# Order of ScalarE's sines, weight splits and first token squares, and of three early loads, in a transformer block on 8 cores

## The chip, the cores and the metric

The kernel runs on the 8 cores of one Trainium2 chip, with no traffic between the cores. Each core has a TensorE (PE in the rows), a VectorE (DVE), a ScalarE (ACT), a GpSimd (POOL) and a SyncE (SP), which here only issues loads. The metric is the device time of the slowest core, in microseconds (us); a verdict compares runs on the same chip.

## The reference

One layer of an encoder block, on 1024 tokens of width 1024, in float32:

```
h   = RMSNorm(x)
z   = h @ W_in            # columns: q | k | v, c_q | c_kv | k_rope, gate_A | gate_B
y_A = window attention(q, k, v)        # ALiBi by positions, sinks, QK-norm
y_B = latent attention(c_q, c_kv, k_rope)   # rotary part: cos, sin of position * inv_freq
m   = sigmoid(gate_A) * (y_A @ W_a) + sigmoid(gate_B) * (y_B @ W_b)
x   = x + m @ W_out
x   = x + relu(RMSNorm(x) @ W_ff1)^2 @ W_ff2
```

Each core computes the output of 128 tokens of its own. For latent attention it needs keys and values of all 1024 tokens, so it computes these itself, in 8 token tiles of 128, its own tile first (tile 0).

## The kernel before, in words

Every engine has a program written out by hand; what one engine needs from another it awaits on a semaphore. So the order of the calls in each engine's block is the order in which the engine works, and an instruction that waits holds up all those behind it.

Weights come in "units" of 128x1024 float32 (512 KB) by SyncE's queue, in the order in which `unit_load` is called. TensorE multiplies in a reduced format, so each weight is split into a high and a low part and three products are taken. `split_hi(u)` on ScalarE (line 698) writes the high part of unit u, `split_lo(u)` on VectorE (lines 1408 and 1413) the low part from the raw unit and the high part. Units 0 to 7 are the first products (q, k, v and c_q of the own tokens, `qkc_unit`), 8 and 9 the second step of the query of latent attention (`uq_unit`, 128x768), 10 to 25 the gates.

Four pieces of work run beside these in the first 45 us:

- `z_tile(n)` on TensorE makes the compressed key of token tile n from the transposed tokens xT. ScalarE reads it (`z_read`, `z_squares`). Tile 1 also supplies the 64 tokens before the own ones (`halo_high`).
- `angles()` on GpSimd (lines 583 to 603) waits for two small loads, the positions and a table of constants (`small_loads`), and computes the angles of the rotary embedding; `sines()` on ScalarE (lines 764 to 767) takes their sine and cosine; `rope_tables()` on GpSimd (lines 606 to 622) multiplies these with the gains.
- `x_square(n)` on ScalarE (line 704) sums the squares of the tokens of tile n as they lie (`x_nat`, a load of 512 KB by `x_nat_load`); its semaphore `x_squared` lets `token_scales(n)` on GpSimd begin and lets SyncE load the next but one such tile.
- The chain of a token tile, for tile 0 first: `kv_tile(0)` on TensorE, once the first products have been read out (`q_read` on VectorE, which also waits for the sines, since it overwrites the angles; `cq_read` and `kva_read` on ScalarE), then `k_square(0)` on ScalarE, and on VectorE `v_read(0)` (waits for `cx_scale` of `token_scales(0)`), `rotate_key(0)` (waits for `c_to_x` of `token_scales(0)` and for the rotary tables) and `key_sum(0)`, in this order. Then `key_scales(0)` on GpSimd (lines 654 to 657; its first instruction, line 656, writes `k_ms`), and so on from tile to tile, GpSimd's program being `angles, rope_tables, token_scales(0), key_scales(0), token_scales(1), key_scales(1), token_scales(2)` and so on.

Behind that come the eight heads of latent attention, the branches, the output and the feed-forward part, from about 107 us to the end.

Of the kernel before, what the change touches and what calls it, by code (L numbers as in the profile page):

```python
# [101 lines left out]
def build(nc, t):  # L102
    with ExitStack() as ctx:
# [322 lines left out]
        def unit_source(u):  # L426
            for first, name in ((U_FF2, "w2"), (U_FF1, "w1"), (U_OUT, "wo"), (U_B, "wb"), (U_A, "wa"),
                                (U_GATE, "wg"), (U_UQ, "wuq"), (U_QKC, "wq")):
                if u >= first:
                    return t[name][u - first]  # L430
# [11 lines left out]
        def unit_width(u):  # L442
            return B_HEADS * QK if U_UQ <= u < U_GATE else W

        def unit_gain(u):

            if u < U_UQ:
                g = G_MIX + u
            elif u < U_GATE:
                g = G_CQ + u - U_UQ  # L450
            elif u < U_A:
                g = G_MIX + (u - U_GATE) % KD
            elif U_FF1 <= u < U_FF2:
                g = G_MLP + (u - U_FF1) % KD
            else:
                return None
            return cols[:, g:g + 1]
# [25 lines left out]
        @block.sync  # L483
        def _(sp):
            def unit_load(u):
                s = SLOT[u]
                if BEFORE[u] is not None:
                    sp.wait_ge(unit_used, BEFORE[u] + 1)
                elif s >= LATE_SLOTS - H_SLOTS:
                    sp.wait_ge(s_done, 1)  # L490
                elif s >= LATE_SLOTS - H_SLOTS - K_SLOTS:
                    sp.wait_ge(kT_done, T)
                elif s >= EARLY_SLOTS:
                    sp.wait_ge(sa_done, 2)
                sp.dma_start(raw[s][:, 0:unit_width(u)], unit_source(u)).then_inc(raw_landed[s], 16)

            def x_load(n):
                if n >= 3:
                    sp.wait_ge(z_done, n - 2)
                if n in (3, 4):  # L500
                    sp.wait_ge(hT_ready, n - 1)
                sp.dma_start(xT[n % 3][:, :, :], t["x_all"][n]).then_inc(xt_landed[n % 3], 16)

            def x_nat_load(n):
                if n >= 2:
                    sp.wait_ge(x_squared, n - 1)
                sp.dma_start(x_nat[n % 2][:, :], t["x_tokens"][n]).then_inc(x_nat_landed[n % 2], 16)

            def first_load(i):
                k = slice(4 * i, 4 * i + 4)  # L510
                w = slice(0, 4 * CR) if i else slice(4 * CR, KD * CR + N_COLS_PADDED)
                sp.dma_start(w_first[:, w], t[("w_first", "w_second")[i]]).then_inc(wckv_landed[i], 16)
                sp.dma_start(xT[0][:, k, :], t["x_first"][i]).then_inc(x0_landed[i], 16)

            def small_loads():
                sp.dma_start(small[:, :], t["small"]).then_inc(small_in, 16)
                sp.dma_start(pos_i[:, :], t["pos_cols"]).then_inc(pos_in, 16)

            def key_positions_load():
                sp.dma_start(pos_key_i[:, :], t["pos_keys"].partition_broadcast(P)).then_inc(key_pos_in, 16)  # L520

            def wkv_load():
                sp.dma_start(wkv_raw[:, :], t["w_ukv"]).then_inc(wkv_landed, 16)

            def mask_loads():
                for dst, src in ((kaT[A_DIM:A_DIM + 2, :, :], "mask_a"), (qaT[A_DIM:A_DIM + 2, :, :], "q_half"),
                                 (qT[QK:QK + 2, :, :], "q_half"), (kT[QK:QK + 2, :, :], "mask_b")):
                    sp.dma_start(dst, t[src]).then_inc(mask_in, 16)

            def bias_load():  # L530
                sp.dma_start(gate[:, :], t["b_gate"].partition_broadcast(P)).then_inc(bias_in, 16)

            def own_load():
                sp.wait_ge(s_done, B_HEADS)
                sp.dma_start(x_own[:, :], t["x_own"]).then_inc(x_own_in, 16)

            def store(i):
                sp.wait_ge(out_ready, i + 1)
                sp.dma_start(t["out"][:, OUT_PARTS[i]], x_own[:, OUT_PARTS[i]]).then_inc(out_written, 16)

            first_load(0)
            first_load(1)
            x_load(1)
            small_loads()
            x_load(2)
            for u in range(U_QKC, U_UQ):
                unit_load(u)
                if u == 3:
                    key_positions_load()
            wkv_load()  # L550
            x_nat_load(0)
            unit_load(8)
            unit_load(9)
            x_nat_load(1)
            unit_load(10)
            unit_load(11)
            mask_loads()
            for n in range(3, T):
                x_load(n)
                unit_load(2 * n + 6)  # L560
                x_nat_load(n - 1)
                unit_load(2 * n + 7)
                if n == 5:
                    bias_load()
            x_nat_load(T - 1)
            for u in range(2 * T + 6, N_UNITS):
                if u == U_A + LATE_SLOTS:
                    own_load()
                unit_load(u)
            for i in range(len(OUT_PARTS)):  # L570
                store(i)
            sp.wait_ge(out_written, 16 * len(OUT_PARTS))
# [112 lines left out]
        def _(act):  # L685
            def split_hi(u):

                s, w = SLOT[u], unit_width(u)
                if u == 0:
                    act.wait_ge(wckv_landed[0], 16)  # L690
                act.wait_ge(raw_landed[s], 16 * LOADS[u])
                if u >= HI_RING:
                    act.wait_ge(unit_used, u - HI_RING + 1)
                g = unit_gain(u)
                start = HALF if u == 0 else 0
                if u == 0:
                    act.activation(w_hi[0][:, 0:HALF], raw[s][:, 0:HALF], ACT.Copy, scale=g).then_inc(first_half_hi, 1)
                act.activation(w_hi[u % HI_RING][:, start:w], raw[s][:, start:w], ACT.Copy, scale=1.0 if g is None else g  # L698
                               ).then_inc(hi_done, 1)

            def x_square(n):

                act.wait_ge(x_nat_landed[n % 2], 16 * (n // 2 + 1))
                act.activation(x_nat[n % 2][:, :], x_nat[n % 2][:, :], ACT.Square, accum_out=x_ss[:, n:n + 1]
                               ).then_inc(x_squared, 1)
# [58 lines left out]
            def sines():  # L764
                act.wait_ge(angle_ready, 2)
                act.activation(sin_t[:, :, :], ang[3][:, :, :], ACT.Sin).then_inc(rope_ready, 1)
                act.activation(cos_t[:, :, :], ang[4][:, :, :], ACT.Sin).then_inc(rope_ready, 1)

            def wkv_high():
                act.wait_ge(wkv_landed, 16)  # L770
                act.activation(wkv_hi[:, :], wkv_raw[:, :], ACT.Copy, scale=cols[:, G_CKV:G_CKV + 1]).then_inc(wkv_hi_done, 1)

            def cq_read():
                act.wait_ge(unit_used, U_UQ)
                act.activation(cq_nat[:, :], PS[:, 5, 256:512], ACT.Copy).then_inc(cq_copied, 1)
# [160 lines left out]
            ckvT_high(1)  # L936
            split_hi(4)
            split_hi(5)
            sines()
            split_hi(6)  # L940
            split_hi(7)
            wkv_high()
            x_square(0)
            split_hi(8)
            cq_read()
            kva_read()
# [968 lines left out]
```

## Time and profile before

| | us |
|---|---|
| time, median of 3 runs | 264.25 (263.15 to 264.75) |
| time of the profiled execution | 264.12 |
| its span (slowest core, core 3) | 262.3 |
| spans of the 8 cores | 258.4 to 262.3 |
| busy in the span: PE, DVE, ACT, POOL | 248.7, 213.4, 199.5, 73.1 |

The page and every view are of core 3 unless another core is named; times in views count from the span's start. The rest of 264.12 less 262.3, 1.82 us, lies outside the span. The busy share of an engine is an average over stages that have different limits: TensorE is busy 95% of the span, but from 27 to 45 us it is busy 14.27 of 18 us, at a mean granted clock of 0.81, and 1.00 is full speed. GpSimd works only in the first 94 us.

### The profile page before, as it was taken

How to read it: one execution, taken by the hardware profiler on the slowest of the kernel's cores; microseconds unless marked ns; L12 is line 12 of the kernel's file. 1: busy time of each engine (PE TensorE's matmuls, PEld its weight loads, DVE VectorE, ACT ScalarE, POOL GpSimd, SP SyncE). 2: the span in 40 equal slices, each digit the busy share in tenths (PEclk: the TensorE clock that was granted, in tenths of full speed). 3: DMA queues.
4: the chain of work that ended last, by engine and by line, in shares of the span. 5: the costliest groups of instructions: out<-in, count | busy, mean ns of one | idle time of the engine just before them, and what ended most of it. 6: DMA issues, size and time to landing. Idle time of an engine off the chain costs nothing.

```text
span 262.3 us, 3761 instructions; the slowest of 8 cores (258.4 to 262.3 us)
## 1 busy us (share of the span) xinstructions
PE 248.7 (95%) x1300; PEld 206.2 (79%) x1300; DVE 213.4 (81%) x286; ACT 199.5 (76%) x291; POOL 73.1 (28%) x116
## 2 busy tenths in 40 slices
PE   7899599999999999999999989999999999999995
PEld 6778378887798887579999768788788888888883
DVE  1466368996899699898785999996999898998982
ACT  3284659799798968677758567799999999778760
POOL 0299864899888663000000000000000000000000
PEclk9999779999999999999999999999999999999999
DMA  6999996899949967299133599999999999999302
GB/s 165 292 335 335 323 325 250 257 283 307 314 153 298 339 216 252 66 292 322 44 82 126 183 269 271 334 311 367 335 345 319 339 325 331 339 317 331 129 1 80
DMA packets 19491, 67.56 MB, mean 258 GB/s; under 512 B 2440, under 2 KB 2954, under 8 KB 19342
## 3 DMA queue, kind: packets, MB, share of 16 engines
q1 hardware_dynamic: 19312, 67.32, 80.0%
q8 instruction: 10, 0.16, 0.3%
q14 instruction: 9, 0.07, 0.1%
q10 hardware_dynamic: 160, 0.00, 0.0%
HBM read 66.78 MB, written 0.52 MB: 257 GB/s over the span
## 4 chain that ended last, share of the span: by engine, by line
PE 56%; POOL 20%; DVE 10%; issue 5%; ACT 4%; DMA 3%; SPq 1%; DVEq 0%; POOLq 0%; ACTq 0%
PE PS L1046 39%; PE PS L1055 6%; PE PS L1246 5%; PE PS L1230 4%; POOL k_scale L578 4%; DMA pos_i<-in_pos_cols 3%; ACT w_hi L698 3%; DVE w_lo L1413 2%; POOL ang L599 2%; POOL ang L600 2%; DVE w_lo L1411 2%; POOL c_to_x L647 1%; POOL k_ms L656 1%; POOL cx_scale L578 1%; POOL cx_ms L640 1%
## 5 line engine op out<-in xcount | busy, mean ns | idle before, releaser
L1413 DVE SCALAR_TENSOR_TENSOR w_lo<-raw,w_first,w_hi 128x1024 fp32r<-128x1024 f32 (+1 forms) x57 | 71.0, 1279 | 11.8 <-ACT w_hi L698 11.6
L698 ACT ACTIVATE w_hi<-raw,w_first 128x1024 fp32r<-128x1024 f32 (+2 forms) x58 | 64.0, 1127 | 6.1 <-PE PS L1046 2.3
L1411 DVE TENSOR_TENSOR w_lo<-raw,w_hi 128x1024 fp32r<-128x1024 f32 x48 | 57.5, 1221 | 4.8 <-ACT w_hi L698 2.3
L698 ACT ACTIVATE w_hi<-raw 128x1024 fp32r<-128x1024 f32 x48 | 50.0, 1058 | 10.1 <-PE PS L1046 10.1
L1075 PE MATMUL PS<-w_first,xT 128*128 128x160 f32 x128 | 20.6, 316 | 1.7 <-DMA xT<-in_x_first 1.2
L1046 PE MATMUL PS<-w_hi,hT_hi 128*128 128x512 f32 (+1 forms) x56 | 18.8, 430 | 3.2 <-ACT w_hi L698 3.1
L1075 PEld LDWEIGHTS PS<-w_first,xT 128*128 128x128 f32 x128 | 19.0, 202 | 2.6 <-DVE w_first L1427 1.8
L1046 PE MATMUL PS<-w_lo,x2T_hi 128*128 128x512 f32 x64 | 20.0, 393 | 0.4 <-DVE w_lo L1413 0.4
L1046 PE MATMUL PS<-w_hi,x2T_hi 128*128 128x512 f32 x64 | 20.2, 397 | 0.0
L1046 PE MATMUL PS<-w_hi,uT_hi 128*128 128x512 f32 x64 | 19.8, 390 | 0.0
L1046 PE MATMUL PS<-w_hi,x2T_lo 128*128 128x512 f32 x64 | 19.8, 390 | 0.0
L1046 PE MATMUL PS<-w_lo,uT_hi 128*128 128x512 f32 x64 | 19.7, 389 | 0.0
L1046 PE MATMUL PS<-w_hi,uT_lo 128*128 128x512 f32 x64 | 19.7, 389 | 0.0
L1046 PE MATMUL PS<-w_lo,hT_hi 128*128 128x512 f32 (+1 forms) x56 | 17.7, 408 | 0.5 <-DVE w_lo L1408 0.4
L1046 PE MATMUL PS<-w_hi,hT_lo 128*128 128x512 f32 (+1 forms) x56 | 16.5, 389 | 0.0
L1246 PEld LDWEIGHTS PS<-v_nat,pT 128*128 128x128 f32 x128 | 15.4, 192 | 1.3 <-ACT pT L875 0.7
L1246 PE MATMUL PS<-v_nat,pT 128*128 128x64 f32 x128 | 15.3, 272 | 0.0
L1046 PEld LDWEIGHTS PS<-w_lo,x2T_hi 128*128 128x128 f32 x64 | 11.8, 188 | 3.5 <-DVE w_lo L1413 1.2
L868 ACT ACTIVATE probs<-PS,b_bias,qb_scale 128x1024 f32<-128x1024 f32 x8 | 9.7, 1207 | 6.0 <-DVE b_bias L1610 5.8
L1046 PEld LDWEIGHTS PS<-w_hi,x2T_lo 128*128 128x128 f32 x64 | 12.0, 188 | 2.6
L1046 PEld LDWEIGHTS PS<-w_lo,uT_hi 128*128 128x128 f32 x64 | 12.0, 188 | 2.5
L1046 PEld LDWEIGHTS PS<-w_hi,uT_lo 128*128 128x128 f32 x64 | 12.0, 188 | 2.5
(244 smaller groups left out, 504.4 us busy)
## 6 DMA issues: line engine op xcount, KB each, us to landing
raw<-in_w SPq DMA_DIRECT2D x64, 512.0 KB, 8.2
raw<-in_wg SPq DMA_DIRECT2D x16, 512.0 KB, 11.6
raw<-in_wq SPq DMA_DIRECT2D x8, 512.0 KB, 12.6
x_nat<-in_x_tokens SPq DMA_DIRECT2D x8, 512.0 KB, 9.9
raw<-in_wo SPq DMA_DIRECT2D x8, 512.0 KB, 8.8
xT<-in_x_all SPq DMA_DIRECT2D x7, 512.0 KB, 12.3
raw<-in_wa SPq DMA_DIRECT2D x4, 512.0 KB, 10.8
raw<-in_wb SPq DMA_DIRECT2D x4, 512.0 KB, 4.4
```

Source lines behind the costliest of these rows:

```text
L578: return pool.tensor_tensor(out, in_, minus_half[0:in_.shape[0], 0:in_.shape[1]], ALU.pow)
L599: then(pool.tensor_scalar(part, turns, pi_part, None, ALU.mult))
L600: then(pool.tensor_tensor(red, angle if pi_part == PI_A else red, part, ALU.subtract))
L698: act.activation(w_hi[u % HI_RING][:, start:w], raw[s][:, start:w], ACT.Copy, scale=1.0 if g is None else g).then_inc(hi_done, 1)
L868: act.activation(probs[h % 2][:, :], pair(s_pair(h)), ACT.Exp, bias=b_bias[:, h:h + 1], scale=qb_scale[:, h:h + 1], accum_out=b_sum[:, h:h ...
L1046: ins = pe.matmul(out, sides[low_side], w[:, c], start=first and n == 0, stop=last and n == 2)
L1055: ins = pe.transpose(out_of(i), tile, ident[0:k, 0:k])
L1075: ins = pe.matmul(PS[:, z_bank(n), 0:CR], xT[n % 3][:, k, :], w_ckv[k], start=k == 0, stop=k == KD - 1)
L1230: ins = pe.matmul(out, q, k[:, c], start=i == 0, stop=i == len(products) - 1)
L1246: ins = pe.matmul(PS[:, 6, h * V_DIM:(h + 1) * V_DIM], pT[h % 2][:, k, :], v_nat[:, k, h * V_DIM:(h + 1) * V_DIM], start=k == 0, stop=k == ...
L1411: dve.tensor_tensor(w_lo[s][:, 0:w], raw[s][:, 0:w], hi, ALU.subtract).then_inc(unit_ready, 1)
L1413: dve.scalar_tensor_tensor(out=w_lo[s][:, 0:w], in0=raw[s][:, 0:w], scalar=g, in1=hi, op0=ALU.mult, op1=ALU.subtract).then_inc(unit_ready, 1)
```

## The change

ScalarE's call of the two sines moves behind the splits of units 6 and 7, the split of the key and value weight (`wkv_high`) and the squares of tile 0. In SyncE's queue the two loads of constants (108 KB and 4.5 KB) move ahead of the load of xT of tile 1 (512 KB). No instruction is added or taken away.

```diff
@@ SyncE
             first_load(0)
             first_load(1)
+            small_loads()
             x_load(1)
-            small_loads()
             x_load(2)
@@ ScalarE
             ckvT_high(1)
             split_hi(4)
             split_hi(5)
-            sines()
             split_hi(6)
             split_hi(7)
             wkv_high()
             x_square(0)
+            sines()
             split_hi(8)
             cq_read()
             kva_read()
```

ScalarE before, from the splits of units 4 and 5 to the first read-out of the first products:

```order
L698 ACTIVATE w_hi<-raw,w_first 128x1024 x2
L766 ACTIVATE sin_t<-ang 128x144
L767 ACTIVATE cos_t<-ang 128x144
L698 ACTIVATE w_hi<-raw,w_first 128x1024 x2
L771 ACTIVATE wkv_hi<-wkv_raw,w_first 128x1024
L704 ACTIVATE x_nat,x_ss<-x_nat 128x1024
L698 ACTIVATE w_hi<-raw,w_first 128x768
L775 ACTIVATE cq_nat<-PS 128x256
```

The same place in the changed kernel:

```order
L698 ACTIVATE w_hi<-raw,w_first 128x1024 x4
L771 ACTIVATE wkv_hi<-wkv_raw,w_first 128x1024
L704 ACTIVATE x_nat,x_ss<-x_nat 128x1024
L766 ACTIVATE sin_t<-ang 128x144
L767 ACTIVATE cos_t<-ang 128x144
L698 ACTIVATE w_hi<-raw,w_first 128x768
L775 ACTIVATE cq_nat<-PS 128x256
```

The sines now stand behind four more instructions, each of which waits for a load of its own, and directly ahead of the split of unit 8.

SyncE's queue, as the difference of the two orders:

```order
 L512 DMA w_first<-in_w_second 128x640
 L513 DMA xT<-in_x_first 128x512
-L502 DMA xT<-in_x_all 128x1024
 L516 DMA small<-in_small 128x216
 L517 DMA pos_i<-in_pos_cols 128x9
-L502 DMA xT<-in_x_all 128x1024
+L502 DMA xT<-in_x_all 128x1024 x2
 L495 DMA raw<-in_wq 128x1024 x4
```

Constants and positions are now the fifth and sixth load instead of the sixth and seventh. Everything from xT of tile 2 on has the same loads ahead of it as before. The programs of TensorE, VectorE and GpSimd are the same in both.

## Rows read from the trace of the kernel before

**Rows 1.** The cores (span in us, mean granted TensorE clock).

```profile
core 0: 260.9 us, clock 0.985
...
core 3: 262.3 us, clock 0.986
core 4: 258.4 us, clock 1.000
```

**Rows 2.** The chain that ended last in order of time, core 3 (start us, us, what).

```profile
3.51 7.62 DMA pos_i<-in_pos_cols
```

**Rows 3.** ScalarE's timeline, core 3 (start us, us, line, operation, [idle before <- releaser]).

```profile
21.53 1.15 ACT L698 ACTIVATE w_hi<-raw,w_first 128x1024 fp32r<-128x1024 f32 x1 [1.27 <-DMA raw<-in_wq]
...
28.75 0.32 ACT L766 ACTIVATE sin_t<-ang 128x144 f32<-128x144 f32 x1 [4.76 <-POOL ang L603]
28.98 0.31 ACT L767 ACTIVATE cos_t<-ang 128x144 f32<-128x144 f32 x1
29.20 2.17 ACT L698 ACTIVATE w_hi<-raw,w_first 128x1024 fp32r<-128x1024 f32 x2
...
32.31 1.04 ACT L704 ACTIVATE x_nat<-x_nat 128x1024 f32<-128x1024 f32 x1
...
37.21 0.38 ACT L775 ACTIVATE cq_nat<-PS 128x256 f32<-128x256 f32 x1 [2.94 <-PE PS L1046]
```

**Rows 4.** TensorE's timeline, core 3.

```profile
10.76 2.44 PE L1075 MATMUL PS<-w_first,xT 128*128 128x160 f32 x16 [0.55 <-DMA xT<-in_x_all]
...
30.38 1.43 PE L1046 MATMUL PS<-w_hi,hT_hi 128*128 128x512 f32 x3 [3.13 <-ACT w_hi L698]
...
38.16 0.47 PE L1098 MATMUL PS<-wkv_hi,ckvT_hi 128*128 128x512 f32 x1
```

**Rows 5.** Windows view of TensorE, core 3 (stretch, us, busy, PEclk, DMA share, GB/s).

```profile
30.00:36.00 6.00, 5.57 (x14) 0.50 1.02 340
```

**Rows 6.** GpSimd's timeline, core 3.

```profile
29.43 0.45 POOL L618 TENSOR_TENSOR cos_k<-cos_t,small 128x128 f32<-128x128 f32 x1 [0.16 <-ACT cos_t L767]
...
30.67 1.46 POOL L621 TENSOR_TENSOR sin_k<-sin_t,small 128x128 f32<-128x128 f32 x1
32.21 1.09 POOL L618 TENSOR_TENSOR cos_q<-cos_t,small 128x16 f32<-128x16 f32 x1
33.25 1.23 POOL L619 TENSOR_TENSOR cos_q<-cos_t,small 128x16 f32<-128x16 f32 x1
34.45 0.23 POOL L620 TENSOR_TENSOR sin_q<-sin_t,minus_gain 128x16 f32<-128x16 f32 x1
...
36.15 0.73 POOL L578 TENSOR_TENSOR cx_scale<-cx_ms,minus_half 128x2 f32<-128x2 f32 x1
36.98 0.34 POOL L647 TENSOR_SCALAR c_to_x<-cx_ms,cx_scale 128x1 f32<-128x1 f32 x1
...
42.50 1.16 POOL L656 TENSOR_SCALAR k_ms<-k_ss,r_ms 128x8 f32<-128x8 f32 x1 [4.72 <-DVE k_ss L1520]
```

**Rows 7.** VectorE's timeline, core 3.

```profile
30.36 2.85 DVE L1413 SCALAR_TENSOR_TENSOR w_lo<-raw,w_first,w_hi 128x1024 fp32r<-128x1024 f32 x2 [4.93 <-ACT w_hi L698]
33.13 1.27 DVE L1441 SCALAR_TENSOR_TENSOR wkv_lo<-wkv_raw,w_first,wkv_hi 128x1024 fp32r<-128x1024 f32 x1
...
40.30 0.75 DVE L1525 TENSOR_SCALAR v_nat<-PS,cx_scale 128x512 f32<-128x512 f32 x1
...
41.64 0.68 DVE L1520 TENSOR_REDUCE k_ss<-k_sq 128x8 f32<-128x512 f32 x1
```

**Rows 8.** SyncE's timeline, core 0: the token load of tile 0 is issued.

```profile
12.03 1.44 SPq L507 DMA_DIRECT2D x_nat<-in_x_tokens  x1
```

**Rows 9.** DMA issues of core 0 at 12.04 us (KB, us to landing).

```profile
x_nat<-in_x_tokens SPq DMA_DIRECT2D x1, 512.0 KB, 18.7
```

**Rows 10.** GpSimd's timeline, core 0.

```profile
40.90 1.16 POOL L656 TENSOR_SCALAR k_ms<-k_ss,r_ms 128x8 f32<-128x8 f32 x1 [3.45 <-DVE k_ss L1520]
```

**Rows 11.** GpSimd's timeline, core 4.

```profile
38.39 1.29 POOL L656 TENSOR_SCALAR k_ms<-k_ss,r_ms 128x8 f32<-128x8 f32 x1 [1.45 <-DVE k_ss L1520]
```

## The prediction, on record before the changed kernel ran

> **What bounds the kernel now.** I read the cores first [rows 1]: the slowest, core 3, has a span of 262.3 us, and the profiled time is 264.12, so 1.82 us lie outside; 264.12 is 0.13 under the median of 264.25. Then the chain of waits. It begins with the positions, issued at 3.51 and landed 7.62 us later, at 11.13 [rows 2], and from there runs through GpSimd's angles, so I went to ScalarE's timeline. ScalarE stood idle for 4.76 us in front of the sines, until GpSimd had the angles [rows 3]. The splits of units 6 and 7 sat behind that wait, from 29.20 on, and so TensorE stood still for 3.13 us [rows 4] and ran the two units at a granted clock of 0.50, which is 1.2 GHz [rows 5]. The first products are read out at 37.21 [rows 3], and 5.29 us later GpSimd gets its first key mean square, `k_ms` of tile 0, at 42.50, after 4.72 us of idle time [rows 6]. From there on, the path goes from tile to tile through GpSimd.
>
> That start is what the end hangs on. On three cores I set span against it: core 3, 262.3 less 42.50; core 0, 260.9 less 40.90; core 4, 258.4 less 38.39 [rows 1, 6, 10, 11]. The rest is 219.8, 220.0 and 220.0. A microsecond at this point is one at the end, although core 4 got its sines earlier by chance and kept the full clock throughout (1.000). So I cost the change by what it does to this one start, on the core where it is latest.
>
> **Part 1, sines later.** Units 6 and 7 had landed when the sines were done: their two splits follow without a wait of their own [rows 3]. Released from GpSimd, TensorE loses its 3.13 us of idle time [rows 4]. Its clock should then still be at 2.4 GHz for the two units. It needed until 37.2 for them from 30.38, 6.8 us, at half speed; at full speed that is 3.4. The first products are then complete by 37.2 - 3.1 - 3.4, about 30.7, or earlier. Alone, that would be worth 6.5 us.
>
> It can't all arrive, since the sines now wait for something else: `x_square(0)` needs tokens that land late. On core 0 they are issued at 12.03 and land 18.7 us later, at 30.73 [rows 8, 9]. The square takes 1.04, the two sines 0.54 (28.75 to 29.29), the hand-over about 0.05 [rows 3]: the sines end at 32.35. On core 3 before, they ended at 29.29. This is the new wait. Behind it on ScalarE stand the split of unit 8 and the read-outs; on VectorE `q_read`; on GpSimd the rotary tables and `token_scales(0)`, which had been hidden under the 4.72 us of idle time [rows 6]. That cover is now used up.
>
> From the end of the sines to `k_ms` I have three bounds:
>
> - Over GpSimd, spacing as before. The tables start at 29.43 and `c_to_x` is done at 37.32 [rows 6], 8.0 after the sines. `cx_scale` is done at 36.88, `v_read(0)` takes from 40.30 to 40.96, then the rotation until 41.64, and `key_sum(0)` and hand-over until 42.50 [rows 6, 7]. With `v_read` at 36.88: 36.88 + 0.66 + 0.68 + 0.86 = 39.1, 9.8 after the sines.
> - Over GpSimd without its neighbour's hold. Three table instructions took 1.46, 1.09 and 1.23 us, while their like took 0.45 and 0.23 [rows 6]. They lie where VectorE's splits run, at 30.36 (two in 2.85 us) and 33.13 (1.27) [rows 7]. Excess: 1.01 + 0.86 + 1.00 = 2.9. Without it the spacing is 6.9.
> - Over ScalarE and TensorE: the split of unit 8 is three quarters of a 128x1024 one (2.17 for two [rows 3]), about 0.9, then the 5.29 from read-out to `k_ms`: 6.2.
>
> In the new order VectorE has finished units 6, 7 and the key weight before the tables start; beside them are the splits of units 8 and 9 alone, each three quarters as long. I take two holds instead of three, of 0.75 us: 6.9 + 1.5 = 8.4, and 8.2 because the second may miss. Thus `k_ms` on core 0 at 32.35 + 8.2 = 40.55, its span 40.55 + 220.0 = 260.55, and the time 262.4.
>
> What holds GpSimd is also a matter of a rule in the Trainium skill ("SBUF — State Buffer", section "Who interferes with whom"): a VectorE instruction with two inputs in SBUF and a GpSimd instruction that reads SBUF exclude each other for the whole instruction, and whoever comes first keeps the ports. By that rule only the splits of units 8 and 9 count here, and `q_read`, whose input is in PSUM, costs GpSimd nothing: the sum stays at 262.4. A plain transfer of the old spacing of 9.8, which knows no such rule, would give 264.0.
>
> **Part 2, constants first.** Positions land earlier, at most by the time of one 512 KB load, 1.5 us at 340 GB/s [rows 5]. Angles then end earlier, which nobody sees: ScalarE reaches the sines only after the tokens have landed, and before that the angles were ready at 28.7 without the move. Worth nothing here. xT of tile 1 now comes behind 112.5 KB more, 0.3 us at the same rate (and two issues of SyncE later), and TensorE was waiting for it (0.55) [rows 4]. ScalarE absorbs that: it waits 1.27 for the load of unit 4 [rows 3], and what lies ahead of that load in the queue has not changed. Cost 0, at most 0.3. SyncE's next token load, which waits for `x_squared`, is issued up to 3 us sooner; it has no wait to remove on the path, cost nothing.
>
> **Sum.** 264.12 less 262.4 is 1.7. Cores with an earlier landing gain more (core 3 was 1.6 later at `k_ms` than core 0), but the slowest counts. Taking into account that the landing on the slowest core varies, I say **262.3 us**, 0.7% under the median.
>
> **Rivals.**
>
> - *As fast as core 4* (chance 0.30). If GpSimd meets one hold or none and the tokens land by 30.0 on all cores, `k_ms` is at 30.0 + 1.63 + 7.2 = 38.8, the span 258.8, the time 260.6. For it: core 4 shows that 258.4 is reachable. Against: one late core of eight is enough.
> - *A new wait eats it all* (0.14). The spacing stays 9.8: core 0 at 42.15, span 262.15, time 264.0. For it: GpSimd is known to be held three times on this stretch. Against: VectorE's long splits are gone from it.
> - *Slower* (0.07). ScalarE's whole queue hangs on one 512 KB load that nothing waited for before. It decides from a landing of 42.50 - 9.8 - 1.63 = 31.1 on with the old spacing, or 32.7 with mine. If it lands at 33.0, the spacing being 9.8, `k_ms` is at 44.4 and the time 266.3, 0.8% slower. Against: 18.7 us is already the long side of the queue.
> - *TensorE starts the tile chain at half clock* (0.09). It is done at 30.7 and starts again on the transposes of c_q near 34, an idle gap as long as the 3.13 us before which its clock fell. At 1.2 GHz each of the 6 products of `kv_tile(0)` takes 0.47 [rows 4] instead of about half, 1.4 more, and the path over TensorE becomes 7.6, still under 8.2; the query products behind it add 2 us to `kv_tile(1)`. If 1 us of that shows, the time is 263.3. By the Trainium skill ("TensorE: Matmul & The Clock Gate", "HAM oscillation — how this bites in real kernels") waits between bursts of products make the next burst start throttled, which speaks against a change that turns one gap into a later one.
>
> The forecast itself keeps 0.40.
>
> **Range and chances.** What a measurement of this kernel can tell from no change is about 1%, 2.6 us: under 261.6 is faster, over 266.9 slower. Forecast: 261.0 to 263.7. With the first rival on the one side and the other three on the other, 8 in 10 lie between 260.1 and 264.5. Faster by over 1%: 0.27 of the first rival and 0.07 from the forecast's lower part, 0.34. Slower: 0.04 of the third rival. Within: 0.62.
>
> **What would show it.** In the changed profile: no idle time of ScalarE on angles; TensorE through units 6 and 7 before 31 at 1.00; ScalarE idle in front of line 704 on the DMA of `x_nat`, until 28.5 to 31; sines within 1.7 us after; `k_ss` no longer preceding a GpSimd wait of 4.7 but of about 2; `k_ms` 8.2 us behind the sines (6.9 to 9.8); 220 us from there to the end. If the rest is not 220, or if VectorE's `v_read(0)` waits for TensorE instead of `cx_scale`, the reasoning is wrong.

## The result, and the profile after

The changed kernel takes 264.91 us (median of 20 runs), the kernel before 264.06 (20 runs beside them). The ratio is 1.0034, with a 95% interval of 1.0019 to 1.0048: **slower by 0.3%**, where I had said 262.3 and 0.7% faster. The profiled execution took 264.47 us and its slowest core, core 7, has a span of 262.7 us, against 262.3 [rows 1]. In some executions, with the change and without it, the cores of one die, or of both, show a lower clock and the time is 5 to 11% longer; the ratios, and the times of the experiments below, are of the other executions.

Cores of the changed kernel, three of eight:

```profile
core 4: 262.4 us, clock 0.993
core 5: 260.4 us, clock 0.993
core 7: 262.7 us, clock 0.985
```

ScalarE's timeline on core 7 answers to [rows 3]:

```profile
27.38 1.16 ACT L771 ACTIVATE wkv_hi<-wkv_raw,w_first 128x1024 fp32r<-128x1024 f32 x1 [0.48 <-DMA wkv_raw<-in_w_ukv]
30.36 1.06 ACT L704 ACTIVATE x_nat<-x_nat 128x1024 f32<-128x1024 f32 x1 [1.82 <-DMA x_nat<-in_x_tokens]
31.32 0.19 ACT L704 ACTIVATION_READ_ACCUMULATOR x_nat<-x_nat 128x1 f32 x1
31.41 0.31 ACT L766 ACTIVATE sin_t<-ang 128x144 f32<-128x144 f32 x1
31.63 0.31 ACT L767 ACTIVATE cos_t<-ang 128x144 f32<-128x144 f32 x1
...
32.70 0.39 ACT L775 ACTIVATE cq_nat<-PS 128x256 f32<-128x256 f32 x1
```

The wait for the angles (4.76 us) is gone. In its place ScalarE waits for the tokens of tile 0, 1.82 us, and the sines end at 31.94. The first products are read at 32.70 instead of 37.21. TensorE shows the gain of which the change speaks; two of its windows (stretch, us, busy, PEclk, DMA share, GB/s), against a clock of 0.50 in [rows 5]:

```profile
28.00:30.00 2.00, 2.00 (x11) 1.00 0.92 255
30.00:32.00 2.00, 2.00 (x12) 1.00 0.95 347
```

The last three products of unit 7, in TensorE's timeline, take 0.74 us together, and they end at 32.66:

```profile
31.92 0.74 PE L1046 MATMUL PS<-w_hi,hT_lo 128*128 128x512 f32 x3
```

GpSimd's timeline on core 7 shows the gain arriving and being spent:

```profile
32.08 0.46 POOL L618 TENSOR_TENSOR cos_k<-cos_t,small 128x128 f32<-128x128 f32 x1 [3.51 <-ACT cos_t L767]
...
33.86 0.82 POOL L618 TENSOR_TENSOR cos_q<-cos_t,small 128x16 f32<-128x16 f32 x1
...
35.01 0.95 POOL L621 TENSOR_TENSOR sin_q<-sin_t,small 128x16 f32<-128x16 f32 x1
...
40.21 2.28 POOL L656 TENSOR_SCALAR k_ms<-k_ss,r_ms 128x8 f32<-128x8 f32 x1 [1.34 <-DVE k_ss L1520]
42.57 1.65 POOL L578 TENSOR_TENSOR k_scale<-k_ms,minus_half 128x8 f32<-128x8 f32 x1
...
46.06 1.79 POOL L578 TENSOR_TENSOR cx_scale<-cx_ms,minus_half 128x2 f32<-128x2 f32 x1
...
51.41 0.24 POOL L640 TENSOR_SCALAR cx_ms<-x_ss 128x1 f32<-128x1 f32 x1 [0.52 <-ACT x_nat L704]
...
58.86 0.37 POOL L656 TENSOR_SCALAR k_ms<-k_ss,r_ms 128x8 f32<-128x8 f32 x1
```

`k_ms` of tile 0 starts at 40.21, 2.3 us earlier than on the slowest core before [rows 6]. The third one, of tile 2, starts at 58.86. For the kernel before, core 3, the same places in GpSimd's timeline, as far as they are not in [rows 6]:

```profile
47.23 0.73 POOL L578 TENSOR_TENSOR cx_scale<-cx_ms,minus_half 128x2 f32<-128x2 f32 x1
48.06 0.79 POOL L647 TENSOR_SCALAR c_to_x<-cx_ms,cx_scale 128x1 f32<-128x1 f32 x1
...
51.60 0.74 POOL L640 TENSOR_SCALAR cx_ms<-x_ss 128x1 f32<-128x1 f32 x1
...
58.95 0.37 POOL L656 TENSOR_SCALAR k_ms<-k_ss,r_ms 128x8 f32<-128x8 f32 x1
```

From the first to the third `k_ms`, core 3 before took 16.45 us and core 7 after 18.65. So between these two slowest cores 2.3 us were won up to the first, and 2.2 lost up to the third. Where they went: `k_ms` of tile 0 takes 2.28 instead of 1.16 (+1.12), `cx_scale` of tile 1 takes 1.79 instead of 0.73 (+1.06), GpSimd waits 0.52 for the squares of tile 2; the `c_to_x` behind it is 0.45 shorter (0.34 for 0.79). That is 2.25, against 2.20 measured. VectorE's timelines say what ran beside. After, core 7:

```profile
39.35 0.68 DVE L1520 TENSOR_REDUCE k_ss<-k_sq 128x8 f32<-128x512 f32 x1
39.95 2.47 DVE L1413 SCALAR_TENSOR_TENSOR w_lo<-raw,w_first,w_hi 128x1024 fp32r<-128x1024 f32 x2
...
45.99 1.28 DVE L1413 SCALAR_TENSOR_TENSOR w_lo<-raw,w_first,w_hi 128x1024 fp32r<-128x1024 f32 x1
```

Before, core 3:

```profile
42.24 1.27 DVE L1413 SCALAR_TENSOR_TENSOR w_lo<-raw,w_first,w_hi 128x1024 fp32r<-128x1024 f32 x1
43.91 1.28 DVE L1413 SCALAR_TENSOR_TENSOR w_lo<-raw,w_first,w_hi 128x1024 fp32r<-128x1024 f32 x1 [0.40 <-ACT w_hi L698]
...
47.36 1.28 DVE L1413 SCALAR_TENSOR_TENSOR w_lo<-raw,w_first,w_hi 128x1024 fp32r<-128x1024 f32 x1
```

Before, the low parts of units 10 and 11 were 0.40 us apart, because the high part of unit 11 was not ready; `k_ms`, begun at 42.50, 0.26 us into the first, ended at 43.66, in that gap. After, ScalarE is ahead of VectorE, the two run back to back from 39.95 to 42.42, and `k_ms`, begun at 40.21, ends at 42.49, behind both. The split of unit 12 started 0.13 us behind `cx_scale` before (47.36 and 47.23) and 0.07 us ahead of it after (45.99 and 46.06). Before, it held the next instruction, `c_to_x`, instead (0.79 for 0.34).

On seven of the eight cores after, `k_ms` is held in this way. Core 5 shows that the total counts, and not `k_ms` alone; VectorE and GpSimd there:

```profile
38.20 2.62 DVE L1413 SCALAR_TENSOR_TENSOR w_lo<-raw,w_first,w_hi 128x1024 fp32r<-128x1024 f32 x2
```

```profile
38.45 1.16 POOL L656 TENSOR_SCALAR k_ms<-k_ss,r_ms 128x8 f32<-128x8 f32 x1 [1.34 <-DVE k_ss L1520]
39.70 2.63 POOL L578 TENSOR_TENSOR k_scale<-k_ms,minus_half 128x8 f32<-128x8 f32 x1
```

Its two splits take 0.15 us longer together than the 2.47 of the other cores. `k_ms` gets in between them (1.16), and the second holds `k_scale` instead (2.63 for 1.65): 3.79 for the two against 3.93 on core 7. From its first `k_ms` to the end 221.9 us pass, hardly less than elsewhere.

I call this the hold theory: the gain is real up to `k_ms` of tile 0, and GpSimd, which is on the path from there on, loses it because VectorE's two-input splits now run beside its instructions in another phase. Rivals: the later load of xT of tile 1 costs the time (loads theory); ScalarE's wait at the halo copies is the loss (in front of the split of unit 13 it stands idle for 5.88 us on core 7 after, for 1.90 on core 3 before); or a load binds the stretch behind `k_ms`.

### The profile page after: what moved, and what is told of

Its sections match the earlier page's. It is cut to its first block, busy times and chain, and to the rows that moved or that the text cites. A ratio compares the mean times of both kernels' runs of the same rounds, so it can differ in the third digit from the quotient of the medians.

```text
span 262.7 us, 3761 instructions; the slowest of 8 cores (260.4 to 262.7 us)
## 1 busy us (share of the span) xinstructions
PE 247.0 (94%) x1300; PEld 205.9 (78%) x1300; DVE 212.8 (81%) x286; ACT 199.9 (76%) x291; POOL 74.8 (28%) x116
## 4 chain that ended last, share of the span: by engine, by line
PE 63%; POOL 9%; DVE 8%; DMA 7%; issue 4%; SPq 4%; ACT 3%; DVEq 0%; POOLq 0%; ACTq 0%
PE PS L1046 40%; PE PS L1055 7%; DMA x_nat<-in_x_tokens 7%; PE PS L1246 5%; PE PS L1230 4%; ACT w_hi L698 2%; SPq L495 2%; POOL k_scale L578 2%; DVE w_lo L1411 2%; PE PS L1098 2%; PE PS L1075 2%; DVE w_lo L1413 1%; POOL cx_scale L578 1%; POOL k_ms L656 1%; PE PS L1179 1%
## 5 line engine op out<-in xcount | busy, mean ns | idle before, releaser
L1075 PE MATMUL PS<-w_first,xT 128*128 128x160 f32 x128 | 22.4, 334 | 2.8 <-DVE w_first L1427 1.9
L1075 PEld LDWEIGHTS PS<-w_first,xT 128*128 128x128 f32 x128 | 20.7, 217 | 3.5 <-DVE w_first L1427 2.1
L1046 PE MATMUL PS<-w_hi,hT_hi 128*128 128x512 f32 (+1 forms) x56 | 17.4, 404 | 0.0
L1046 PE MATMUL PS<-w_lo,hT_hi 128*128 128x512 f32 (+1 forms) x56 | 16.4, 382 | 0.2 <-DVE w_lo L1413 0.2
L1046 PE MATMUL PS<-w_hi,hT_lo 128*128 128x512 f32 (+1 forms) x56 | 15.9, 377 | 0.0
```

The source lines that it names most:

```text
L1046: ins = pe.matmul(out, sides[low_side], w[:, c], start=first and n == 0, stop=last and n == 2)
L1075: ins = pe.matmul(PS[:, z_bank(n), 0:CR], xT[n % 3][:, k, :], w_ckv[k], start=k == 0, stop=k == KD - 1)
```

## The experiments

Each ran beside runs of the kernel before on the same chip; ratios are to that kernel. The kernel after has 1.0034.

**Sines alone.** The change without its second part:

```diff
-            small_loads()
             x_load(1)
+            small_loads()
```

> Only the sines are moved; the two loads of constants stay behind xT of tile 1. Hold theory (GpSimd is held while VectorE's splits of units 10, 11 and 12 run, after a start of k_ms of tile 0 near 40.2): the tokens of tile 0 land at 28.4 to 30.7 in either order, the sines are gated by them, so the time is that of the change, 0.2 to 0.5% over before, with a first k_ms of about 2.3 us. Rival, loads theory (the late xT of tile 1 costs the time): 0.5 to 0.9 us less than the change, the same as before or better.

Measured: 264.78 us, ratio 1.0036 (1.0020 to 1.0052), first `k_ms` of 2.27 or 2.28 us on all 8 cores, `cx_scale` of tile 1 of 1.79 or 1.80. The sines ended between 30.5 and 32.7. The loss belongs to the sines' move, and the loads theory falls. One thing came out otherwise than expected: the tokens were not what the sines waited for on every core. On four cores they waited 0.40 to 1.51 us for the angles; ScalarE on core 4:

```profile
32.03 0.32 ACT L766 ACTIVATE sin_t<-ang 128x144 f32<-128x144 f32 x1 [1.19 <-POOL ang L603]
```

From line 593 to the last of line 603 the angles took 18.9 to 20.3 us on seven of the cores, where before it was 16.0 to 17.5. VectorE's splits of units 6 and 7 and of the key weight, which had followed the sines, now run beside them. With the constants first, as in the change, the angles are done at 24.3 to 27.3 and nobody waits for them.

**Loads alone.** The kernel before with `small_loads()` ahead of `x_load(1)`.

> Only the loads are moved; the sines stay ahead of the splits of units 6 and 7. Hold theory: positions at about 9, angles 1.5 to 2.3 us earlier, sines near 26.8 as on core 4 before, TensorE's gap shorter, k_ms of tile 0 near 38.5 to 39.5 and 1.2 to 1.3 us long, since GpSimd and VectorE keep the phase they had before: time 260.5 to 262.5, 0.6 to 1.4% faster than before. Loads theory: the later xT of tile 1 eats it, no gain or 0.3% slower.

Measured: 262.36 us, ratio 0.9950 (0.9930 to 0.9970), faster. The sines ended at 26.6 to 27.8. `k_ms` of tile 0 started at 38.0 to 40.0 and took 1.16 to 1.35; `cx_scale` of tile 1 took 0.72 or 0.73 on every core. Behind it the cores are less alike than before: 219.9 to 221.3 us from the first `k_ms` to the end. The half of the change that I had priced at nothing is worth 0.5% alone, and the other half takes it away and more.

**Sines behind unit 7 only.** The change, with `sines()` between `split_hi(7)` and `wkv_high()`, so that they don't wait for tokens.

> The change, but the sines directly behind the split of unit 7, ahead of the key weight and the squares of tile 0. The sines no longer wait for the tokens: they end near 28.5 to 29, the tables near 32, then GpSimd waits for the squares (31.5). Hold theory: k_ms of tile 0 is 1.5 to 2.5 us earlier than in the change (near 38), about half of it is lost again on splits; time 262.5 to 263.5, 0.3 to 0.6% faster than before. Rival, a load binds the stretch behind k_ms (tokens of tile 2 or units 12 to 14 land at 43 to 48 in any order): time as the change, 264.9, however early k_ms is.

Measured: 262.57 us, ratio 0.9951 (0.9933 to 0.9969). `k_ms` of tile 0 started at 37.5 to 39.4. The ratio is that of the loads alone, so the sines' new place by itself shows no gain even here. What it shows beyond that is a comparison within one execution, since the phase differs between cores. Core 2 and core 0, in GpSimd's timeline, first core 2:

```profile
38.28 0.28 POOL L656 TENSOR_SCALAR k_ms<-k_ss,r_ms 128x8 f32<-128x8 f32 x1 [1.55 <-DVE k_ss L1520]
38.65 2.50 POOL L578 TENSOR_TENSOR k_scale<-k_ms,minus_half 128x8 f32<-128x8 f32 x1
...
42.90 0.73 POOL L578 TENSOR_TENSOR cx_scale<-cx_ms,minus_half 128x2 f32<-128x2 f32 x1
43.73 1.38 POOL L647 TENSOR_SCALAR c_to_x<-cx_ms,cx_scale 128x1 f32<-128x1 f32 x1
```

```profile
38.40 2.27 POOL L656 TENSOR_SCALAR k_ms<-k_ss,r_ms 128x8 f32<-128x8 f32 x1 [1.34 <-DVE k_ss L1520]
40.75 1.65 POOL L578 TENSOR_TENSOR k_scale<-k_ms,minus_half 128x8 f32<-128x8 f32 x1
...
44.24 1.79 POOL L578 TENSOR_TENSOR cx_scale<-cx_ms,minus_half 128x2 f32<-128x2 f32 x1
```

Both started within 0.2 us of each other. On core 2 `k_ms` slips through in 0.28 and the instruction behind it is held instead (2.50 for 1.65), by less: together 2.78, against 3.92 on core 0. It has no hold in `cx_scale`, 1.06 less, but the split of unit 12, which comes later there (43.76), holds `c_to_x` instead, 1.04 more (1.38 for 0.34 on core 0): these two cancel. Core 2's span was 258.5, 220.2 us behind `k_ms`; core 0's was 260.6, 222.2 behind. Of the 2.0 us between them, 1.14 are in `k_ms` and `k_scale`. Another 0.53 is core 0's wait for the squares of tile 2, which core 2 hasn't got; the rest is small differences. So the hold at `k_ms` and ScalarE's wait are seen here, and the hold at `cx_scale` is only seen to move.

**Halo copies later.** The change, with ScalarE's two copies, which wait for `cx_scale` of tile 1, behind `z_squares(3)` instead of behind `split_hi(12)`.

```diff
-                if n == 0:
-                    halo_scales()
                 for u in other_splits:
...
                     z_squares(n + 3)
+                if n == 0:
+                    halo_scales()
```

> The change, with ScalarE's two small copies for the halo (which wait for cx_scale of tile 1, 4.6 us in the change) moved behind the squares of tile 2 and the read-out of z of tile 3. Hold theory: GpSimd's wait of 0.5 us for the squares of tile 2 goes, but the split of unit 13 comes earlier and may hold GpSimd; time 264.0 to 264.9, 0 to 0.9 us under the change. Rival, ScalarE's wait is the loss itself: 1.5 to 2 us under the change, near 263.

Measured: 263.84 us, ratio 0.9996 (0.9978 to 1.0014). Against the change's ratio that is 0.4%, 1.0 us, a little more than the hold theory's range of 0 to 0.9. From the second to the third `k_ms` it takes 9.4 us instead of 10.0, and to the end 221.4 to 221.9 instead of 221.9 to 222.5. Both long instructions stay (2.27, 1.79). So ScalarE's wait is 0.6 of the 2.1 us of loss in the profile, and not the whole. That the time fell by 1.0 and not by 0.6 is not explained; the intervals of the two ratios are 0.3 to 0.4% wide.

**No two-input split beside the chain.** The change, with VectorE's low parts of units 10, 11 and 12 written by a memset. This kernel leaves three low parts out of the result, so it shows a cause and is no version to use:

```diff
+                elif u in (10, 11, 12):
+                    dve.memset(w_lo[s][:, 0:w].bitcast(F32), 0.0).then_inc(unit_ready, 1)
```

> The change, with the low parts of units 10, 11 and 12 written as zeros by a memset, which reads nothing, instead of the split with two inputs; these three low parts are left out of the result. Hold theory: the first k_ms takes 0.3 to 0.4 us instead of 2.28 and cx_scale of tile 1 takes 0.73 instead of 1.79; from k_ms of tile 0 to the end 219.2 to 220.3 us instead of 222.1, time 262.2 to 263.4 (the halo copies' wait or the landing of unit 13 may keep up to 0.5 of it). Rival, the two instructions are long for another reason (a wait for data, GpSimd's own jitter): they stay at 2.28 and 1.79, time 264.9.

Measured: 263.02 us, ratio 0.9944 (0.9920 to 0.9969). GpSimd and VectorE on its slowest core, core 6:

```profile
39.47 0.28 POOL L656 TENSOR_SCALAR k_ms<-k_ss,r_ms 128x8 f32<-128x8 f32 x1 [1.33 <-DVE k_ss L1522]
...
43.31 0.72 POOL L578 TENSOR_TENSOR cx_scale<-cx_ms,minus_half 128x2 f32<-128x2 f32 x1
...
48.65 0.24 POOL L640 TENSOR_SCALAR cx_ms<-x_ss 128x1 f32<-128x1 f32 x1 [1.61 <-ACT x_nat L704]
```

```profile
39.45 0.91 DVE L1411 MEMSET w_lo<- 128x1024 f32 x1 [0.16 <-issue]
40.53 0.91 DVE L1411 MEMSET w_lo<- 128x1024 f32 x1 [0.16 <-issue]
```

A memset of 0.91 us starts 0.02 us ahead of `k_ms`, and `k_ms` takes 0.28. All 8 cores have 0.28 and 0.72 or 0.73. The second `k_ms` starts 5.6 us behind the first, where the change has 8.5 to 8.7. This is the direct evidence for the hold. Seven cores keep the 3 us nearly whole, with 218.9 to 219.7 us from the first `k_ms` to the end; core 6 waits 1.61 us for the squares of tile 2, 1.1 more than the change, and has 220.6. Against the change's ratio the time is 0.9% lower, 2.4 us. The memsets are also 0.4 us shorter each than the splits. That alone would win nothing here, since in the change VectorE, done with the two splits at 42.42, waited 1.83 us for `k_scale`. With the hold gone, though, the second memset ends at 41.44 and `k_scale` at 41.48; two splits of 2.47 from 39.45 on would end at 41.92, so by this estimate up to 0.4 of the 3 us needs the shorter instructions too.

**One input instead of two.** The same three low parts by a multiplication of the raw unit with zero, `tensor_scalar` with one SBUF input.

> As the one with the memset, but the three low parts are written by a multiplication of the raw unit with zero, an instruction with one SBUF input; they are left out of the result again. If only instructions with two SBUF inputs hold GpSimd, k_ms is 0.3 to 0.4 us and the time that of the memset kernel, 262.2 to 263.4. If any long VectorE instruction that reads SBUF holds it, k_ms stays above 1 us and the time lies between the memset kernel's and the change's.

Three low parts are left out of the result here too. Measured: 263.49 us, ratio 0.9980 (0.9957 to 1.0004). `k_ms` takes 1.08 or 1.09 on all cores, so one input too can hold GpSimd. On core 6:

```profile
41.10 1.29 DVE L1411 TENSOR_SCALAR w_lo<-raw 128x1024 fp32r<-128x1024 f32 x2
...
45.95 0.68 DVE L1411 TENSOR_SCALAR w_lo<-raw 128x1024 fp32r<-128x1024 f32 x1
```

```profile
41.35 1.09 POOL L656 TENSOR_SCALAR k_ms<-k_ss,r_ms 128x8 f32<-128x8 f32 x1 [1.34 <-DVE k_ss L1522]
```

Two of these take 1.29 together and one 0.68, half of what the two-input form takes for the same shape, and `k_ms` again ends only behind both. The first of my two readings had been that only two inputs hold; it is wrong. By the Trainium skill ("SBUF — State Buffer", section "Who interferes with whom") a `tensor_scalar` can run in a mode that uses both of VectorE's ports, and then whichever of VectorE and GpSimd comes first blocks the other for the whole instruction; the halved duration and the hold agree with that. The memset's 0.28 agrees with the other side of the rule.

**Split of unit 11 behind the scaling of the keys.** The change, complete:

```diff
             split_lo(10)
-            split_lo(11)
             key_scale(0)
             key_rope(0)
+            split_lo(11)
```

> The change, complete, with VectorE's split of unit 11 behind the scaling of the first keys instead of ahead of it. Hold theory: k_ms of tile 0 is then held by one split only, 1.16 us instead of 2.28, and GpSimd's next instructions start 1.1 earlier; the split now lies beside token_scales(1) and holds one of its instructions by up to 1 us, so that 0 to 1.1 us remain: time 263.8 to 264.9, k_ms of tile 1 0 to 1.1 us earlier. Rival, the length of k_ms has nothing to do with the split behind it: 2.28 as before, time 264.9.

Measured: 264.88 us, ratio 1.0018 (0.9997 to 1.0040), not told apart from the change. `k_ms` takes 1.16 on all 8 cores, as expected, and the second `k_ms` starts 7.3 to 7.9 us behind the first instead of 8.5 to 8.7. But the split holds something else instead, on core 4 the next scale's mean square, and one further on:

```profile
45.99 1.14 POOL L643 TENSOR_SCALAR cx_ms<-c_ss,x_eps 128x1 f32<-128x1 f32 x1
...
48.30 0.90 POOL L647 TENSOR_SCALAR c_to_x<-cx_ms,cx_scale 128x1 f32<-128x1 f32 x1
```

On core 6 and on core 4 the third `k_ms` is held as well (1.27 and 1.20 for 0.37). From the first `k_ms` to the end it takes 220.7 to 220.9 us on four cores and 221.7 to 222.1 on the other four, instead of 221.9 to 222.5. So on half of the cores the reordering took about 1.2 us of holds away, on the others it mostly moved them; the time of the slowest core doesn't show a gain.

**Tokens ahead of the key weight.** The change, with `x_nat_load(0)` ahead of `wkv_load()` on SyncE and `x_square(0)`, `sines()` ahead of `wkv_high()` on ScalarE.

> The change, with the tokens of tile 0 loaded ahead of the key weight, and on ScalarE the squares and sines ahead of the key weight's split. If the landing of the tokens gates the sines, these end 1.3 to 2 us earlier (near 29.8 instead of 31.6). Hold theory: the key weight's split then lies beside the rotary tables as before, so k_ms of tile 0 gains only 0.5 to 1.5 us (38.3 to 39.3), holds behind it unchanged: time 263.5 to 264.4. Rival, the landing is all: 1.5 to 2 us, time near 263.0.

Measured: 263.87 us, ratio 0.9988 (0.9969 to 1.0007); sines ended at 29.2 to 31.2 instead of 30.2 to 31.9, `k_ms` of tile 0 started at 38.1 to 40.1. Over the 8 cores the median end of the sines moved from 31.4 to 29.7, that of the start of `k_ms` only from 39.7 to 39.5: the landing gates the sines, but it is not all. The expected gain of 0.5 to 1.5 us at `k_ms` did not come, and the holds behind it did not stay as they were. Only core 3 has the change's pair of 2.27 and 1.79. On four cores `k_ms` takes 0.28 and `k_scale` behind it 2.49 or 2.50, and three of them wait 0.71 to 1.37 us for the squares of tile 1. From `k_ms` to the end it is 220.6 to 222.1 us.

**Both improvements at once.** Sines behind unit 7 and halo copies later; and loads alone with the halo copies later.

> Sines directly behind the split of unit 7 and the halo copies behind the squares of tile 2. If both gains add: 262.7 less 0.5 to 1.0, 261.7 to 262.2, 0.7 to 0.85% faster than before, the fastest so far. Rival, the split of unit 13 now runs earlier and holds GpSimd: 262.7, no gain.

> Only the loads moved, plus the halo copies later. The chain from k_ms of tile 0 to the end took 219.9 to 221.3 us with the loads alone; if ScalarE's wait in front of the squares of tile 2 is in it, it falls to 219.2 to 220.0 and the time to 261.4 to 262.0. Rival, nothing waits for those squares in this order: 262.4.

Measured: 263.79 us, ratio 0.9963 (0.9940 to 0.9986); and 262.97 us, 0.9953 (0.9933 to 0.9973). Both expected times, 261.7 to 262.2 and 261.4 to 262.0, were missed: neither gain adds to what its half had. The rows of the first, core 7, GpSimd and ScalarE, say why:

```profile
51.37 0.24 POOL L640 TENSOR_SCALAR cx_ms<-x_ss 128x1 f32<-128x1 f32 x1 [4.06 <-ACT x_nat L704]
```

```profile
46.26 1.15 ACT L698 ACTIVATE w_hi<-raw,w_first 128x1024 fp32r<-128x1024 f32 x1 [2.98 <-DMA raw<-in_wg]
...
49.09 1.15 ACT L698 ACTIVATE w_hi<-raw,w_first 128x1024 fp32r<-128x1024 f32 x1 [1.68 <-DMA raw<-in_wg]
```

With the tile chain this early, the load stream is the next bound: ScalarE waits 2.98 and 1.68 us for units 12 and 13, the squares of tile 2 stand behind them, and GpSimd waits 4.06 us for these. On this core the second `k_ms` started at 45.3, the earliest but one in that run, and the third at 58.8, the latest. Core 5 has the same wait (3.91 us); these two have 223.1 and 223.4 us from the first `k_ms` to the end, the other six 220.7 to 221.5. In the second of the two kernels the longest such waits are 2.65 and 1.81 us.

## Why the prediction was wrong

**The step that failed** is the first one: that 220 us pass from `k_ms` of tile 0 to the end, whatever the change does. 219.8 to 220.3 held on all 8 cores of the kernel before, and what they share is the phase between VectorE and GpSimd at that place, that is, which instruction of the one runs beside which of the other: `k_ms` took 1.16 us on seven of them and 1.29 on one, `cx_scale` 0.72 or 0.73 on all. The cores differed in when they came to this point, not in what ran beside it; a change of order alters exactly the latter. In the change it is 221.9 to 222.5. The number that does hold is one further on: from `k_ms` of tile 2 to the end 203.3 to 204.2 us pass on all 88 profiled cores of before, after and nine experiments; only the kernel with unit 11 moved has up to 204.8, on the core where this `k_ms` is itself held for 1.27.

Point by point:

- *Sines end 1.6 us behind the landing of the tokens*: 30.36 to 31.94 on core 7, 1.6. Right, with landings as in the kernel before.
- *8.2 us from there to `k_ms`, two holds of 0.75*: 31.94 to 40.21 is 8.3; two instructions were long, by 0.59 and 0.72 (0.82 and 0.95 for 0.23). Right, and not for core 7 alone: it is 8.2 to 8.4 on all 8 cores. Forecast for the slowest core 40.55, measured 40.28 (core 4). I knew the hold, and used it up to `k_ms` only; I did not ask what it does to the instructions behind, on the same two engines, in the next 20 us. That is where the missing 2.1 us are.
- *1.7 us less at the end*: none of it arrived. On the slowest cores 1.12 and 1.06 us went into the two holds and 0.52 into the wait for the squares of tile 2, less 0.45.
- *Loads first are worth nothing*: the times agree with it within this change (1.0036 without them, 1.0034 with them). The reason given, that the angles are ready by 28.7 in any case, is wrong: without the loads first they were done at 28.0 to 32.0 and four cores waited for them. By themselves the loads are worth 0.5%.
- *First products complete by 30.7 or earlier*: not on the slowest core, where the last of them ended at 32.66. TensorE had run from 12 to 18 us at a mean granted clock of 0.67 there, against 1.00 on core 3 before; that this made it late is likely and not separated. The read-out at 32.70 followed directly.
- *A wait for the tokens instead of the angles*, with read-outs queued behind: there, 1.82 us. `v_read(0)` waits for `cx_scale` (2.13 us), as the prediction required, and GpSimd waits 1.34 before `k_ms` where about 2 was said.
- *The rivals*: TensorE's clock did not fall behind the first products: the gap there was 0.47 us and not 3, and the stretch from 34 to 40 us shows 1.00. "A new wait eats it all" and "slower" named the spacing up to `k_ms` and the landing; neither grew. The time came out between the two, by a mechanism that none of them had.

Shown by runs: that the sines' move behind the tokens loses and the loads' move gains; that what VectorE runs beside `k_ms` and `cx_scale` sets their length (memset, one input, and for `k_ms` the moved split); that ScalarE's halo copies are on the path in the new order. The measured medians differ by 0.85 us, the two slowest spans by 0.4. The 2.3 us won at `k_ms` compare two slowest cores. Over all 8 cores the median start of `k_ms` moved from 40.9 to 39.7, by 1.2 us; with 2.1 lost behind it that makes 0.9 slower, and the median span of the cores did go from 261.0 to 261.85. Read off the slowest core of one profile, the gain looks larger than it is.

## What to carry to other kernels

A constant distance from an event to the end, even on eight cores, is only as good as the phase that they share; before using it as an exchange rate, look at what the neighbour engine runs beside the next few instructions of the path. Where GpSimd is on the critical path, count VectorE's instructions that can hold it: before the change 4.72 us of idle time followed three holds and hid them, and taking such idle time out puts each hold on the path. And of a change in two parts, time each alone: here the plain one gave 0.5% (262.36 us; with the sines behind unit 7 the complete change reached the same, 0.9951), and the one that put a load's landing in front of the sines took it back.

## What the runs showed of the hardware

- A GpSimd instruction held by VectorE did not get in between two splits that ran back to back: wherever the two took 2.47 or 2.48 us together, on 30 cores of six kernels, `k_ms` took 2.27 or 2.28. Very little room is enough: where they took 2.49, 2.51 and 2.62 together (three cores), `k_ms` took 1.16 and the instruction behind it was held instead, 2.50 to 2.63 for 1.65. With 0.40 us between the splits `k_ms` took 1.16 too. Free, it takes 0.28.
- Whether a GpSimd instruction is held depends on less than 0.1 us. `cx_scale` took 0.73 us when it began 0.13 ahead of a split and 1.79 when it began 0.07 behind the start of one. With the tokens ahead of the key weight, `k_ms` took 0.28 on core 0, where it began 0.03 ahead (39.99 and 40.02), and 1.32 on core 7, where it began 0.03 behind (38.58 and 38.55).
- A VectorE memset of 128x1024 float32 (0.91 us) held neither `k_ms` nor `cx_scale`; a one-input multiplication of the same shape (0.68 us) does: `k_ms` took 1.08 or 1.09 beside two of them.
